# One block for the front of a hybrid mixer: products, gate and two convolutions on three engines

**Trace summary.** The page is one execution under the profiler, slowest core; times in us unless marked ns, Lnnn a source line. Parts: engine busy times, 40 slices in busy tenths (PEclk is TensorE's granted clock), DMA queues, the critical chain, the costliest instruction groups (busy, mean ns, idle before and its releaser), DMA issues. The chain is left out here.

```text
span 3551.8 us, 44234 instructions
## 1 busy us (share of the span) xinstructions
PE 2759.7 (78%) x17884; PEld 1864.3 (52%) x17884; DVE 1225.1 (34%) x1840; ACT 809.0 (23%) x1132; POOL 247.1 (7%) x214
## 2 busy tenths in 40 slices
PE   5677589999991397478778734998637998989699
PEld 4546334444440384223222213985534997988598
DVE  2344411111115524400000034534852545435453
ACT  1131011111110222111111103320132434333443
POOL 0000320000004000210000020000000000000000
PEclk8898799999995699689999976999869998999899
DMA  5454559999997511579999964423013544433342
GB/s 238 186 229 196 220 224 421 422 423 422 422 397 251 170 71 66 203 309 427 428 428 428 427 238 159 186 107 144 26 73 148 196 166 166 165 128 119 143 186 92
DMA packets 125191, 839.04 MB, mean 236 GB/s; under 512 B 33529, under 2 KB 35641, under 8 KB 70873
## 3 DMA queue, kind: packets, MB, share of 16 engines
q1 hardware_dynamic: 87832, 742.16, 51.8%
q0 software_dynamic: 20544, 50.39, 3.9%
q10 hardware_dynamic: 16640, 44.05, 3.2%
HBM read 792.39 MB, written 63.14 MB: 241 GB/s over the span
## 5 line engine op out<-in xcount | busy, mean ns | idle before, releaser
L1467 PE MATMUL psum<-experts_ahead_ring_up,moe_cols 128*64 128x512 f32 x2048 | 456.1, 598 | 0.0
L2011 PE MATMUL psum<-second_x_hi,ffn_up_hi 128*128 128x256 f32 x1408 | 402.4, 286 | 45.5 <-DVE ffn_up_lo L2086 45.5
L2011 PE MATMUL psum<-second_x_lo,ffn_up_hi 128*128 128x256 f32 x1408 | 401.7, 285 | 0.0
L2011 PE MATMUL psum<-second_x_hi,ffn_up_lo 128*128 128x256 f32 x1408 | 401.6, 285 | 0.0
L1488 PE MATMUL psum<-experts_ahead_ring_down,experts_ahead_counting 128*64 128x512 f32 x1024 | 273.3, 682 | 105.9 <-issue 105.9
L2011 PEld LDWEIGHTS psum<-second_x_hi,ffn_up_hi 128*128 128x128 f32 x1408 | 273.8, 194 | 48.2 <-DVE ffn_up_lo L2086 46.8
L1467 PEld LDWEIGHTS psum<-experts_ahead_ring_up,moe_cols 128*64 128x64 f32 x2048 | 141.7, 137 | 268.3 <-issue 266.4
L2011 PEld LDWEIGHTS psum<-second_x_lo,ffn_up_hi 128*128 128x128 f32 x1408 | 273.8, 194 | 1.4
L2011 PEld LDWEIGHTS psum<-second_x_hi,ffn_up_lo 128*128 128x128 f32 x1408 | 273.6, 194 | 0.0
L1678 DVE TENSOR_TENSOR experts_gated<-experts_silu,psum 128x256 f32<-128x256 f32 (+1 forms) x104 | 38.5, 370 | 617.3 <-ACT experts_silu L1592 617.3
L2086 DVE TENSOR_TENSOR ffn_up_lo<-second_ring_up,ffn_up_hi 128x4096 fp32r<-128x4096 f32 x44 | 194.4, 4425 | 121.3 <-ACT ffn_up_hi L2048 121.3
(11 more groups left out here) (424 smaller groups left out, 4260.8 us busy)
## 6 DMA issues: line engine op xcount, KB each, us to landing
experts_ahead_ring_up<-in_experts SPq DMA_DIRECT2D x138, 2048.0 KB
experts_ahead_ring_down<-in_experts SPq DMA_DIRECT2D x138, 1024.0 KB, 16.7
second_ring_up<-in_ffn SPq DMA_DIRECT2D x44, 2048.0 KB
second_ring_down<-in_ffn SPq DMA_DIRECT2D x44, 1024.0 KB, 5.0
results<-experts_y ACTq DMA_DIRECT2D x64, 512.0 KB
second_ring_up<-in_attn_w_qkv SPq DMA_DIRECT2D x9, 2048.0 KB, 7.6
results<-ab_att_zeros SPq DMA_DIRECT2D x28, 512.0 KB, 12.9
ab_ahead_ab_in_w<-in_w_mod SPq DMA_DIRECT2D x6, 2048.0 KB
```

What stands on the lines that cost most here:

```text
L1467: last = nc.tensor.matmul(psum[64 * e:64 * e + 64, bank, :], x[:, k, 64 * e:64 * e + 64], w[:, k, :, :].rearrange("p a n -> p (a n)"), sta ...
L2011: last = nc.tensor.matmul(psum[:, 2 * m + kind, 0:LAT], w[:, j, k, at], h[:, k, :], start=k == 0 and which == 0, stop=k == KD - 1 and whic ...
```

**Timings so far.**

- time of the profiled execution: 3553.86 us
- its span: 3551.8 us
- TensorE busy: 2759.7 us (78%)
- VectorE busy: 1225.1 us (34%)
- ScalarE busy: 809.0 us (23%)
- mean granted TensorE clock: 0.887

**Task.**

```python
def conv_ssd_mixer(u, w_in, ...):
    proj = u @ w_in
    conv_in, z, xbc, dt_raw = jnp.split(proj, [s0, s1, s2], axis=-1)   # 2048, 1024, 1536, 16 columns
    ya = conformer_conv(conv_in, conv_dw_w, conv_dw_b, conv_ln_g, conv_ln_b)
    yb = mamba2_ssd(z, xbc, dt_raw, ...)
    return jnp.concatenate([ya, yb], axis=-1) @ w_out

def conformer_conv(u, w_dw, b_dw, ln_g, ln_b):
    val, gate = jnp.split(u, 2, axis=-1)
    hid = causal_depthwise_conv(val * jax.nn.sigmoid(gate), w_dw, b_dw)   # 31 taps, 1024 channels
    return jax.nn.silu(layer_norm_2(hid, ln_g, ln_b))

def mamba2_ssd(z, xbc, dt_raw, conv_w, ...):
    xbc = jax.nn.silu(causal_depthwise_conv(xbc, conv_w, conv_b))         # 4 taps, 1536 channels
    ...
```

**Patch.** The stages from the products of value and gate to the narrow convolution become one block, `hybrid_front_stage`. All ten chunks go through one weight stream: two slots are filled ahead, as before, and a third slot is the buffer `second_ring_down`, which the feed-forward stages use and which is free here. The order of the products is value and gate tile by tile, then `xbc`, `z` and the time step, through six banks that ScalarE alone drains, with the sigmoid in the drain of a gate. Tiles 0, 1, 4 and 5 of the wide convolution stay fused multiply-adds of VectorE. For tiles 2, 3 and 6, 7, ScalarE writes each tap's product into a ring of four pairs, and VectorE adds the pair in one instruction. ScalarE makes three such pairs after each drain from the ninth group on. The narrow convolution runs in two halves, around the subtraction of the mean.

```diff
-    def __init__(self, nc, st, name, chunks, depth=3, starts=True, buffer=None):
+    def __init__(self, nc, st, name, chunks, depth=3, starts=True, buffer=None, later=None):
         self.nc, self.chunks = nc, chunks
-        self.depth = min(depth, len(chunks))
-        self.wbuf = buffer if buffer is not None else st.sbuf(f"{name}_w", [P, self.depth, max(w.shape[-1] for w in chunks)])
+        self.ahead = min(depth, len(chunks))
+        self.wbuf = buffer if buffer is not None else st.sbuf(f"{name}_w", [P, self.ahead, max(w.shape[-1] for w in chunks)])
+        self.slots = [self.wbuf[:, k, :] for k in range(self.ahead)]
+        if later is not None:
+
+            self.slots.append(later)
+        self.depth = len(self.slots)
         self.loaded = [st.sem(f"{name}_loaded{i}") for i in range(self.depth)]
         if starts:
             self.start()
@@ -134,11 +139,11 @@
         with self.nc.Block() as block:
             @block.sync
             def _(sp):
-                for c in range(self.depth):
+                for c in range(self.ahead):
                     self.load(sp, c)
     def buffer(self, c):
-        return self.wbuf[:, c % self.depth, 0:self.chunks[c].shape[-1]]
+        return self.slots[c % self.depth][:, 0:self.chunks[c].shape[-1]]
     def load(self, sp, c):
         sp.dma_start(self.buffer(c), self.chunks[c]).then_inc(self.loaded[c % self.depth], 16)
...
-class CausalConv:
...
-def silu_conv_stage(nc, name, padded, out, taps, bias):
...
-def gate_and_state_products(nc, psum, cols, stream, z, xbc, dt_raw, conv):
...
-def glu_stage(nc, val_gate, hidden, pad):
...
-def conformer_norm_stage(nc, psum, hid, cat, averager, gain_cols, shift_cols, square):
...
+def hybrid_front_stage(nc, psum, stream, cols, hid, cat, z, xbc, mixed, dt_raw, tables, square):
+    pad, ssm_pad = CONV_TAPS - 1, SSM_TAPS - 1
+    with Stage(nc, "front") as st:
+        tapped = st.sbuf("tapped", [P, 4, 2, LAT])
...
         block = st.block()
+        banks, MEAN, VAR = 6, 6, 7
+        groups = [(2 * half + kind, ("val", "gate")[kind], 4 * half, t) for half in range(2) for t in range(4) for kind in range(2)]
+        for c, kind, first in ((4, "xbc", 0), (5, "xbc", 4), (6, "xbc", 8), (7, "z", 0), (8, "z", 1), (9, "dt", 0)):
+            groups += [(c, kind, first, t) for t in range(4 if kind == "xbc" else 2)]
+        n_small = 7
+        def done_by(chunk):
+            return max(g for g, group in enumerate(groups) if group[0] == chunk) + 1
+        def drained(m):
+            return 8 * (m // 4) + 2 * (m % 4) + 2
+        whole, shared = (0, 1, 4, 5), (2, 6)
+        gate_order = [(0, 1), (1, 1), (2, 2), (4, 2), (6, 2)]
+        gated_by = {m + k: n + 1 for n, (m, width) in enumerate(gate_order) for k in range(width)}
+        taps_after = {g: 3 for g in range(8, len(groups))}
+        tap_list = [(pair, j) for pair in range(2) for j in range(CONV_TAPS)]
+        @block.sync
+        def _(sp):
+            sp.dma_start(taps[:], tables["conv_taps"]).then_inc(small, 16)
...
+            for c in range(stream.ahead, 10):
+                if c >= stream.depth:
+                    sp.wait_ge(products, done_by(c - stream.depth))
+                stream.load(sp, c)
+        @block.tensor
+        def _(pe):
+            for g, (c, kind, first, t) in enumerate(groups):
+                if t == 0:
+                    stream.wait(pe, c)
+                if g >= banks:
+                    pe.wait_ge(moved, g - banks + 1)
+                w = stream.buffer(c).rearrange("p (k n) -> p k n", k=KD)
+                for k in range(KD):
+                    if c < 7:
+                        last = nc.tensor.matmul(psum[:, g % banks, 0:LAT], w[:, k, t * P:(t + 1) * P], cols[:, k, :], start=k == 0, stop=k == KD - 1)
+                    else:
+                        width = BANK if kind == "z" else SSM_HEADS
+                        last = nc.tensor.matmul(psum[:, g % banks, 0:width], cols[:, k, t * P:(t + 1) * P], w[:, k, :], start=k == 0, stop=k == KD - 1)
+                last.then_inc(products, 1)
+                if g == done_by(7) - 1:
+                    pe.wait_ge(small, 16 * n_small)
+                    for m in whole:
+                        pe.wait_ge(tapped_v[m], CONV_TAPS)
+                    pe.wait_ge(added, 2 * (CONV_TAPS - 1))
+                    for m in range(KD):
+                        last = nc.tensor.matmul(psum[:, MEAN, 0:LAT], avg[:], hid_conv[:, m, :], start=m == 0, stop=m == KD - 1)
+                    last.then_inc(means, 1)
+            for m in range(KD):
+                pe.wait_ge(squared, m + 1)
+                last = nc.tensor.matmul(psum[:, VAR, 0:LAT], avg[:], square[:, m, :], start=m == 0, stop=m == KD - 1)
+            last.then_inc(variances, 1)
         @block.scalar
         def _(act):
+            def shared_tap(pair, j):
+                if j == 0:
+                    act.wait_ge(small, 16 * n_small)
+                    act.wait_ge(gated, gated_by[shared[pair]])
+                else:
+                    before = pair * (CONV_TAPS - 1) + j - 1 - 4
+                    if before >= 0:
+                        act.wait_ge(added, before + 1)
+                for n in range(2):
+                    m = shared[pair] + n
+                    source = hid[:, m, j:j + LAT]
+                    if j == 0:
+                        ins = nc.scalar.activation(hid_conv[:, m, :], source, ACT.Identity, scale=taps[:, m, 0:1], bias=shift[:, m:m + 1])
+                    else:
+                        ins = nc.scalar.activation(tapped[:, (pair * (CONV_TAPS - 1) + j - 1) % 4, n, :], source, ACT.Copy, scale=taps[:, m, j:j + 1])
+                ins.then_inc(tapped_s, 1)
+            taps_made = 0
+            for g, (c, kind, first, t) in enumerate(groups):
+                act.wait_ge(products, g + 1)
+                bank = psum[:, g % banks, :]
+                if kind == "val":
+                    ins = nc.scalar.activation(val[:, first + t, :], bank[:, 0:LAT], ACT.Copy)
+                elif kind == "gate":
+                    ins = nc.scalar.activation(gate[:, first + t, :], bank[:, 0:LAT], ACT.Sigmoid)
+                elif kind == "xbc":
+                    ins = nc.scalar.activation(xbc[:, first + t, ssm_pad:], bank[:, 0:LAT], ACT.Copy)
+                elif kind == "z":
+                    ins = nc.scalar.activation(z[:, t, first * BANK:(first + 1) * BANK], bank, ACT.Copy)
+                else:
+                    ins = nc.scalar.activation(dt_raw[:, t, :], bank[:, 0:SSM_HEADS], ACT.Copy)
+                ins.then_inc(moved, 1)
+                for _ in range(min(taps_after.get(g, 0), len(tap_list) - taps_made)):
+                    shared_tap(*tap_list[taps_made])
+                    taps_made += 1
+            for m in range(6):
+                act.wait_ge(ssm_tapped, 6 * (SSM_TAPS - 1) + m + 1)
+                nc.scalar.activation(mixed[:, m, :], mixed[:, m, :], ACT.Silu).then_inc(activated, 1)
             for m in range(KD):
                 act.wait_ge(centred, m + 1)
+                nc.scalar.activation(square[:, m, :], hid_conv[:, m, :], ACT.Square).then_inc(squared, 1)
+            for m in range(6):
+                act.wait_ge(ssm_tapped, 6 * SSM_TAPS + 6 * (SSM_TAPS - 1) + m + 1)
+                nc.scalar.activation(mixed[:, 6 + m, :], mixed[:, 6 + m, :], ACT.Silu).then_inc(activated, 1)
             act.wait_ge(shifted, 1)
             nc.scalar.activation(rstd[:], rstd[:], ACT.Sqrt).then_inc(rooted, 1)
             for m in range(KD):
                 act.wait_ge(scaled, m + 1)
+                nc.scalar.activation(cat[:, m, :], hid_conv[:, m, :], ACT.Silu, scale=ln_gain[:, m:m + 1], bias=ln_shift[:, m:m + 1]).then_inc(activated, 1)
+        def tap(source, w, j, b, out):
+            if j == 0:
+                return nc.vector.tensor_scalar(out, source[:, 0:LAT], w[:, 0:1], b, ALU.mult, ALU.add)
+            return nc.vector.scalar_tensor_tensor(out, source[:, j:j + LAT], w[:, j:j + 1], out, ALU.mult, ALU.add)
+        @block.gpsimd
+        def _(pool):
+            nc.gpsimd.memset(hid[:, :, 0:pad], 0.0).then_inc(padded, 1)
+            nc.gpsimd.memset(xbc[:, :, 0:ssm_pad], 0.0).then_inc(padded, 1)
+        @block.vector
+        def _(dve):
+            v = nc.vector
+            chain = Chain(dve, chain_sem)
+            dve.wait_ge(small, 16 * n_small)
+            dve.wait_ge(padded, 2)
+            def gate_tiles(n):
+                first, width = gate_order[n]
+                ks = slice(first, first + width)
+                dve.wait_ge(moved, drained(first + width - 1))
+                v.tensor_tensor(hid[:, ks, pad:pad + LAT], val[:, ks, :], gate[:, ks, :], ALU.mult).then_inc(gated, 1)
+            def wide(m, j):
+                if j == 0:
+                    dve.wait_ge(gated, gated_by[m])
+                else:
+                    dve.wait_ge(tapped_v[m], j)
```

(121 more changed lines are left out.)

**Outcome.** Run time went down by 1.6%.

The kernel takes 3498.24 us (median of four, 3494.81 to 3502.35) against 3553.64 us before: a ratio of 0.9838, 95% interval 0.9822 to 0.9855, 55.4 us faster. The profiled execution spans 3493.0 us, the shortest of the four; before it was 3551.8 us.

What follows compares the result with a forecast made beforehand. VectorE's last taps would fall about 110 us in, TensorE's products sum to 133 us; with the tail the front ends at 152, with waits 155 us. 209 - 155 removes 54 us: 3498 us, range 3486 to 3514.

Steps and rivals of the forecast that it cites:

- The mechanism: Front of the hybrid mixer: VectorE starts wide taps at the first gated tile, about 11 us in, its work moving under the products.
- 133 us of products without the weight wait: TensorE's own work in the front of the mixer, summed as 58 + 42 + 33 us.
- its allowance for waits: End of the front block: 3 us for weight waits and semaphores, moving the end from about 152 to 155 us.
- Six SiLU that it put behind the variances: Tail of the front block: after the last variances, six more SiLU, then a tail like the earlier 6.7 us.
- hardly shrinks, it moves: VectorE's wide convolution: 124 taps stay (49 us), the other 124 become 60 additions (41 us), now under the products.
- The mis-sized term: ScalarE's share of the wide convolution: 124 scaled copies near 0.5 us each, as in its scaled SiLU.
- a near tie: Per group in the front block: three pairs and a drain 3.4 us on ScalarE against 3.45 us of TensorE.
- The rival that was named: Ring of four: ScalarE and VectorE wait on each other at 60 shared taps, undrained banks stop TensorE; slower, chance 0.02.
- the 3560 named with it: Kernel time in us if waits of over 0.9 us at each shared tap used up the 54 us gain.

**Why the prediction was right, and which term was mis-sized.**

The forecast was 3498 us with a range of 3486 to 3514; the measured time is 3498.24 us, against 3553.64 before. The mechanism held; that the two agree to 0.24 us is luck. The forecast had the front of the mixer, from the first product of value and gate to the last SiLU, fall from 209 to 155 us, 54 us less. It fell from 208.9 to 151.3, 57.7 us less, and the medians by 55.4.

**The main cause.** The taps of the wide convolution, about 98 us of VectorE, used to start when all value and gate products and the gate stage were done, 68 us into this stretch (2455.89 - 2387.56). VectorE's timeline before:

```profile
2455.89 2.68 DVE L2379 TENSOR_SCALAR hyb_conv_hid_conv<-hyb_hid,hyb_conv_conv_w,hyb_conv_conv_b 128x256 f32<-128x256 f32 x8 [4.05 <-PEq L134]
2458.48 95.11 DVE L2383 SCALAR_TENSOR_TENSOR hyb_conv_hid_conv<-hyb_hid,hyb_conv_conv_w,hyb_conv_hid_conv 128x256 f32<-128x256 f32 x240
```

As written, the forecast has VectorE start the taps only after all of TensorE's products. That is not so: the products of `z`, `xbc` and the time step (2462.04 to 2536.26) already ran beside the taps, and what the change could add was the overlap with the products of value and gate. Now the first tap starts 10.0 us in, behind the first gated tile (2395.95 - 2385.91), and the others run under the products. With all taps left on VectorE, the kernel still took 3497.52 us. With VectorE in that same kernel held back until all value and gate products were drained, it took 3542.07 us and the stretch 202.0 us in place of 154.6. So the early start is worth 47 us of the 57.7 by which the stretch became shorter; 6.9 are left for the merged stages.

**TensorE as the new limit.** The forecast added up 133 us of products without the weight wait, and put the end at 152 to 155 us. The last product of the time step ended 133.9 us into the block (2519.85 - 2385.91), and the block at 151.3. With seven of eight products of the second half of `z` left out behind the means, 12 us of TensorE, the kernel was 12.3 us faster, which shows that the products set the end and not VectorE's chain.

That 133.9 meets the 133 is chance: it holds 3.45 us of the means and 0.86 us of a wait for weights, which the sum left out, so the products themselves took 129.6 us. Part of the difference is the clock: the two halves of `z` took 29.3 us before, the first 4 us at a granted clock of 0.60 behind 16 us of idle TensorE, and take 27.5 us now at 1.00. Behind the last product the forecast had 19 us, or 22 with its allowance for waits, and it took 17.3. Six SiLU that it put behind the variances ran beside them; but the variances ended 4.2 us behind the last square, at a granted clock of 0.50 and then 0.64.

**VectorE's work "hardly shrinks, it moves".** It held: the 60 additions were forecast at 41 us and are 41.0 us busy, and the conv ended 110.3 us in, forecast about 110. It follows, and the forecast did not draw it, that ScalarE's half of the taps is worth nothing measurable in the time (3498.24 us with it, 3497.52 without) and at most 3.3 us of the stretch. It saves VectorE 124 taps of 0.40 us and costs it 60 additions that start 0.60 us or more apart (a tap's 0.48 us busy or an addition's 0.68 overlaps the next) and 8.0 us of waits; the rest is hidden under TensorE's products.

**The mis-sized term.** ScalarE's scaled copy was taken as 0.5 us, from scaled SiLUs that read both a scale and a shift from memory. The copies read only a scale, and started 0.40 us apart. ScalarE's timeline after, one drain (the copy of a finished bank of products) and its six copies:

```profile
2430.23 0.39 ACT L2460 ACTIVATE front_gate<-psum 128x256 f32<-128x256 f32 x1 [0.68 <-PE psum L2415]
2430.51 2.49 ACT L2450 ACTIVATE front_tapped<-hyb_hid,front_taps 128x256 f32<-128x256 f32 x6
2433.69 0.39 ACT L2458 ACTIVATE front_val<-psum 128x256 f32<-128x256 f32 x1 [0.68 <-PE psum L2415]
```

Six copies took 2.49 us, so a group of three pairs and a drain is 2.77 us against 3.45 us of TensorE, with 0.68 us idle in place of a near tie. It moved nothing, because the taps are issued three per drain and so follow TensorE's groups. The Trainium skill, "ScalarE: Activation LUTs", section "What ACT_TABLE_LOAD costs", gives 186 ns plus 0.833 ns per column for an activation, about 93 ns more per operand read from memory, and about 93 ns of overlap between neighbours. An estimate from it for 256 columns is 492 ns with one such operand and 585 ns with two, 0.40 and 0.49 us apart; the trace agrees, with 496 ns for the copy and 587 ns for the scaled SiLU. ScalarE's first tap of a tile, which is no SiLU but reads a scale and a shift, also takes 588 ns.

**The rival that was named.** ScalarE hands its scaled copies to VectorE through a ring of four pairs, which could have made the two wait for each other, over 0.9 us at each of 60 taps for the gain to go (at 0.9 us that sum gives 3552 us; the 3560 named with it stand for 1.0). VectorE waited 8.0 us in all, 0.13 us a tap, and no full bank stopped TensorE: among its products it waited 0.9 us for one chunk of weights and nowhere for a drain.

**What was given back.** The narrow convolution, 21.9 us behind the norm before (2574.62 to 2596.47), runs under products now. Still the time from the last wide tap to the end of the stretch fell only from 42.9 to 40.9 us, because the second half of `z` and the time step, 17 us of TensorE, moved behind the means, and the squares and variances of the norm are programmed behind them: the tiles had their means taken off at 2507.97, and the first square started at 2523.23.

**What to carry to other kernels.**

When one engine starts a long stretch of work only when another has finished its own, cut the first one's output into tiles in the order the second one can use them, and see how early the second can start: that paid here (47 us), and splitting the second one's work over a third engine did not (3 us at most). Before giving work to an idle engine, compare the end of the helped engine with that of the next limit; here VectorE's last tap was 2.8 us ahead of TensorE with help, and 1 us behind without. After an overlap like this, look at what now stands last on the new limit, and whether it has to: 12 us of products behind the means were worth 12 us of the kernel.

**What the runs showed that was not expected.**

With the chain of one tile alone on VectorE, twelve fused taps took 6.21 us, 0.52 us apart, where two or more tiles take turns they are 0.40 us apart. So a tap that needs the result of the one before costs 0.12 us more, and two tiles in turn are enough to hide it: 25 taps of two tiles took 9.98 us, and with all taps left on VectorE the last 71, in turns between tiles, took 28.19 us, both 0.40 us apart.

In the stretch the granted clock of TensorE rose from 0.83 to 0.95 as its gaps closed. Where TensorE had stood idle for 48.16 us, because VectorE was held back, the 16 records of the means took 5.36 us, the first 2.4 us at a granted clock of 0.50 (the lower level, 1.2 GHz); where it had been busy until then they took 3.62 us at 1.00 (2.4 GHz). In the changed kernel the 16 records of the variances took 6.26 us, the first 2.3 us of them at 0.50, behind the products of the time step, 16 columns each, and 3.84 us of idle TensorE. Before the change they followed the means after 1.03 us of idle and took 3.72 us at 1.00.
